# Sample attention with 32-column matmuls on four quarters of the output rows

## The chip, the cores and the metric

The kernel runs on the eight NeuronCores of one Trainium2 chip, each with its own program data and no exchange between them. The time is the device time of the slowest core, in microseconds (us).

## The reference, cut to what matters

One step of a layer with two gated branches. The change touches one piece: the forgetting attention of the 64 *sample* frames, 16 heads of 64, over 256 cached keys and the 64 new ones.

```python
def _fox_sample(q, k, v, logf, cache_k, cache_v, cache_logf):
    k_all = jnp.concatenate([cache_k.astype(k.dtype), k], axis=1)
    v_all = jnp.concatenate([cache_v.astype(v.dtype), v], axis=1)
    ...
    s = jnp.einsum('bqhd,bkhd->bhqk', q, k_all, preferred_element_type=jnp.float32) * scale
    s = s + (c_t[:, :, p_len:, None] - c_t[:, :, None, :])
    ...
    s = jnp.where(kpos[None, :] <= qpos[:, None], s, -jnp.inf)
    p = jax.nn.softmax(s, axis=-1)
    return jnp.einsum('bhqk,bkhd->bqhd', p.astype(v.dtype), v_all)
```

Everything else (projections, prompt attention over 1024 frames, the retention branch, merge, output projection, MLP) is the same before and after.

## The kernel before

Each core owns 128 prompt frames and 8 sample frames (OWN_S = 8), together 136 columns (M). Activations lie transposed: channels on the 128 partitions, frames along the free dimension. Weights come from memory in *units* of 128x1024 f32 through a ring of five slots (RING). SyncE issues the loads in one fixed order and waits before each until the unit five places earlier has been used up (semaphores spent). The order around the change is GA0..7, GB0, GB1, CK0, CK1 (cached keys), GB2..5, CV0, CV1 (cached values), GB6, GB7, then BA0..7 (branch projection), WO, UP, DN.

`own(u, o, rhs)` (its matmuls are recorded at L1353) multiplies one unit: eight matmuls of 128 weight columns by 136 frames, accumulated in one PSUM bank. GA and GB are gate projections of the own frames; they don't depend on the attention, and TensorE's program puts them between the attention's steps, so that ScalarE and VectorE can work meanwhile.

Each engine has an order written out by hand, and waits on semaphores. TensorE's order in the part in question:

1. Prompt values of the last head pair (L1660).
2. **Sample scores** (L1709, L1710). Heads come in eight pairs. The tile qb holds, for pair p, 128 columns that are zero except at the 16 rows of that pair (2 heads x 8 frames), so that all pairs can be accumulated into one 128x320 result in bank 3: row 16p + 8a + n is head 2p + a, frame n. For each pair: one matmul against the 64 new keys (k_s), one against the 256 cached keys (ring). Then the causal mask (L1714) and the forget sums (L1715).
3. GB2, GB3, GB4, while VectorE takes the row maximum (L1226), ScalarE the exponentials (L841) and VectorE scales the rows (L1232).
4. Three transposes of the probabilities (L1721), then GB5, while VectorE copies them into ps_t (L1266 to L1268).
5. **Sample values** (L1732, L1735). For each pair, 128 columns of values as weights and all 128 columns of ps_t streamed, in three steps (two cache tiles, then the new frames): 24 matmuls, each with a 128x128 result into banks 0 and 1, of which only 2 blocks of 64x8 are wanted. The last gives pv_done.
6. ScalarE copies the low 64 partitions' blocks of all pairs to o_fox (L851, semaphore o_low) and VectorE the high ones' (L1270, o_high), from a strided view of banks 0 and 1. Meanwhile TensorE does GB6 and GB7.
7. BA0 waits for o_low and o_high and streams o_fox.

Of the kernel before, what the change touches and what calls it, by code (L numbers as in the profile page):

```python
# [21 lines left out]
ACT = mybir.ActivationFunctionType  # L22
# [4 lines left out]
P = 128  # L27
D = 1024
DC = D // P
# [13 lines left out]
BANK = 512  # L43
HF, DF = 16, 64
# [159 lines left out]
def slot_of(u):  # L204
    return u % RING


def memory(nc):
# [4 lines left out]
    def place(name, shape, dt=F32):  # L213
        size = 4 * int(np.prod(shape[1:]))
        t = nc.alloc_sbuf_tensor_at(name, shape, dt, offset=at[0])
        at[0] += size + 31 & ~31
        tensors[name] = t
# [98 lines left out]
    place("es", [P, SKEYS]); place("ps_t", [P, 3, P]); place("o_step", [P, M])  # L316
# [5 lines left out]
def build(nc, ins, outs):  # L322
# [61 lines left out]
    o_inverse = sem("o_inverse")  # L384

    def wait_loaded(engine, u):
        engine.wait_ge(loaded[slot_of(u)], 16 * (u // RING + 1))
# [8 lines left out]
    def ring(u):  # L396
        return mem["ring"][:, slot_of(u), :]
# [23 lines left out]
    half = lambda a: slice(a * DF, (a + 1) * DF)  # L421
    pair_blocks = lambda g, t: (HOME[2 * g, t], HOME[2 * g + 1, t])
# [158 lines left out]
    def _(act):  # L581
# [223 lines left out]
        def merge_gate(o):  # L805
            wait_done(act, (U_GA + U_GB)[o])
            dst = mem["ga" if o < DC else "gb"][:, o % DC, :]
            nc.scalar.activation(dst, own_bank(O_GA + o), ACT.Sigmoid).then_inc(taken[(O_GA + o) % 3], 1)
# [39 lines left out]
        for o in range(DC + GB_FIRST, 2 * DC - 2):  # L848
            merge_gate(o)
        act.wait_ge(pv_done, PAIRS + 1)  # L850
        nc.scalar.activation(mem["o_fox"][half(0), :, OWN_P:M],  # L851
                             psum[half(0), 0:PAIRS * 144].rearrange("p (b n) -> p b n", n=144)[:, :, 0:OWN_S],
                             ACT.Copy).then_inc(o_low, 1)
        for o in range(2 * DC - 2, 2 * DC):
            merge_gate(o)
# [27 lines left out]
    def _(dve):  # L883
# [350 lines left out]
        for p in range(PAIRS):  # L1234
# [23 lines left out]
            for a in range(2):  # L1258
# [11 lines left out]
        nc.vector.tensor_copy(mem["o_fox"][half(1), :, OWN_P:M],  # L1270
                              psum[half(1), 0:PAIRS * 144].rearrange("p (b n) -> p b n", n=144)[:, :, OWN_S:2 * OWN_S])\
            .then_inc(o_high, 1)
# [66 lines left out]
    def _(pe):  # L1339
# [16 lines left out]
        def own(u, o, rhs, wait=None):  # L1356
            own_start(o)
            unit(u, own_bank(o), rhs, wait=wait).then_inc(spent[slot_of(u)], 1)
# [345 lines left out]
        for p in range(PAIRS):  # L1704
            u = U_CK[p // 4]
            if p % 4 == 0:
                wait_loaded(pe, u)
            q = mem["qb"][:, p * P:(p + 1) * P]
            mm(out[:, PAST:SKEYS], q, mem["k_s"][:, p, :], start=p == 0, stop=False, skip_group_check=True)  # L1709
            last = mm(out[:, 0:PAST], q, ring(u)[:, (p % 4) * PAST:(p % 4 + 1) * PAST], start=False, stop=False,  # L1710
                      skip_group_check=True)
            if p % 4 == 3:
                last.then_inc(spent[slot_of(u)], 1)
# [13 lines left out]
        for u in U_CV:  # L1727
            wait_loaded(pe, u)
        for p in range(PAIRS):
            pair = slice(p * P, (p + 1) * P)  # L1730
            for t in range(2):
                last = mm(bank(p // 4, P, (p % 4) * P), ring(U_CV[t])[:, pair], mem["ps_t"][:, t, :], start=t == 0, stop=False)  # L1732
                if p == PAIRS - 1:
                    last.then_inc(spent[slot_of(U_CV[t])], 1)
            last = mm(bank(p // 4, P, (p % 4) * P), mem["v_s"][:, pair], mem["ps_t"][:, 2, :], start=False, stop=True)  # L1735
        last.then_inc(pv_done, 1)
        for o in range(GB_FIRST + 4, DC):
            own(U_GB[o], O_GB + o, h_own)

# [169 lines left out]
```

## Time and profile before

| | us |
|---|---|
| median of 3 runs | 772.79 |
| lowest, highest run | 772.01, 774.0 |
| the profiled execution's own time | 770.93 |
| its span on core 0, the slowest | 769.1 |
| spans of the eight cores | 765.6 to 769.1 |

Granted TensorE clock: 0.997 to 0.999 of full speed on every core. Of core 0's span TensorE's matmuls cover 98%, VectorE 43%, ScalarE 27%, GpSimdE 11%. An f32 matmul appears in the profile as two records, each a weight load (PEld, LDWEIGHTS) and a stream (PE, MATMUL); records overlap, so the distance between starts tells the rate, and the ends are modelled.

### The profile page before, as it was taken

To read this page: it belongs to the slowest core of one execution; us is meant where nothing else is said; L and a number is where in the kernel's file an instruction comes from. 1 tells how busy PE (TensorE), PEld (TensorE's weight loads), DVE (VectorE), ACT (ScalarE), POOL (GpSimd) and SP (SyncE) were. 2 spreads that over 40 slices of the span, in tenths; PEclk is the share of its full clock that TensorE was granted. 3 is DMA by queue.
4 is the path that set the end of the run, shared out by engine and by line. 5 is a ranking of instruction groups with operands and counts; after the bars stand their busy time and mean duration, and the time that the engine had idled before them with its cause. 6 is when DMAs were issued, how large, how long until landed. Compare 5 with 4: busy or idle time off the path is not lost.

```text
span 769.1 us, 13395 instructions; the slowest of 8 cores (765.6 to 769.1 us)
## 1 busy us (share of the span) xinstructions
PE 756.8 (98%) x5719; PEld 747.5 (97%) x5719; DVE 329.2 (43%) x677; ACT 206.2 (27%) x412; POOL 87.8 (11%) x103
## 2 busy tenths in 40 slices
PE   9989999999999999999999999999999999999996
PEld 9989999999999899999999999999999999999996
DVE  5855313245785353334555644555433134332011
ACT  6711101022322122222444433435223301111000
POOL 0343323320001022001101101011020000000000
PEclk9999999999999999999999999999999999999999
DMA  8781525163204782384012112110146698888983
GB/s 267 240 263 55 140 81 159 62 197 100 85 32 145 257 281 83 114 281 131 4 55 68 59 53 66 55 60 17 49 140 204 220 289 275 291 279 278 293 284 129
DMA packets 33435, 118.07 MB, mean 154 GB/s; under 512 B 4296, under 2 KB 4872, under 8 KB 33376
## 3 DMA queue, kind: packets, MB, share of 16 engines
q1 hardware_dynamic: 30384, 109.01, 43.8%
q0 software_dynamic: 2272, 6.26, 2.5%
q10 hardware_dynamic: 720, 1.95, 1.0%
q8 instruction: 46, 0.75, 0.4%
q14 instruction: 13, 0.11, 0.0%
HBM read 114.76 MB, written 2.43 MB: 152 GB/s over the span
## 4 chain that ended last, share of the span: by engine, by line
PE 93%; DMA 4%; DVE 2%; ACT 1%; SPq 0%; issue 0%; DVEq 0%
PE psum L1353 39%; PE psum L1370 22%; PE psum L1592 12%; PE psum L1507 7%; DMA ring<-in_w_ret 2%; PE psum L1660 2%; PE psum L1471 2%; PE psum L1649 2%; DMA x<-in_x_t 1%; DVE rs L905 1%; PE psum L1642 1%; PE psum L1598 1%; PE psum L1639 1%; PE psum L1537 1%; PE psum L1710 1%; PE psum L1732 0%
## 5 line engine op out<-in xcount | busy, mean ns | idle before, releaser
L1370 PE MATMUL psum<-h,wk 128*128 128x384 f32 (+1 forms) x576 | 97.5, 329 | 0.0
L1370 PEld LDWEIGHTS psum<-h,wk 128*128 128x128 f32 x576 | 96.7, 188 | 0.3
L1592 PE MATMUL psum<-wv,h 128*128 128x256 f32 (+1 forms) x768 | 95.6, 284 | 0.0
L1353 PE MATMUL psum<-h_own,ring 128*128 128x136 f32 x768 | 92.6, 279 | 2.7 <-DMA ring<-in_w_ret 2.7
L1353 PEld LDWEIGHTS psum<-h_own,ring 128*128 128x128 f32 x768 | 90.7, 190 | 3.5 <-DVE q_raw L944 3.1
L1592 PEld LDWEIGHTS psum<-wv,h 128*128 128x128 f32 x768 | 93.4, 188 | 0.0
L1370 PE MATMUL psum<-h,w_hi 128*128 128x384 f32 (+1 forms) x288 | 70.7, 329 | 0.0
L1353 PE MATMUL psum<-u,ring 128*128 128x136 f32 x512 | 59.6, 279 | 0.0
L1353 PEld LDWEIGHTS psum<-u,ring 128*128 128x128 f32 x512 | 59.5, 190 | 0.0
L1353 PE MATMUL psum<-h,ring 128*128 128x136 f32 x480 | 55.9, 279 | 0.0
L1353 PEld LDWEIGHTS psum<-h,ring 128*128 128x128 f32 x480 | 55.7, 190 | 0.0
L1370 PEld LDWEIGHTS psum<-h,w_hi 128*128 128x128 f32 x288 | 50.5, 188 | 0.2
L1370 PE MATMUL psum<-h,w_lo 128*128 128x384 f32 (+1 forms) x144 | 47.1, 327 | 0.0
L568 POOL CAST k_st<-k_st 64x1024 fp32r<-64x1024 f32 x16 | 16.6, 1041 | 210.9 <-ACT k_st L758 210.4
L1507 PE MATMUL psum<-s_hi,hf_hi 128*128 128x384 f32 (+1 forms) x128 | 40.6, 317 | 0.0
L1180 DVE TENSOR_TENSOR k_st<-psum,k_st 64x384 fp32r<-64x384 f32 (+1 forms) x48 | 24.5, 511 | 35.3 <-ACT k_st L758 34.2
L1507 PE MATMUL psum<-s_hi,hf_lo 128*128 128x384 f32 (+1 forms) x128 | 39.6, 310 | 0.0
L1507 PE MATMUL psum<-s_lo,hf_hi 128*128 128x384 f32 (+1 forms) x128 | 39.6, 309 | 0.0
L758 ACT ACTIVATE k_st<-psum 64x384 fp32r<-64x384 f32 (+1 forms) x48 | 21.6, 451 | 57.3 <-PE psum L1370 56.7
L1353 PE MATMUL psum<-sh,ring 128*128 128x136 f32 x256 | 31.4, 279 | 1.5 <-DMA ring<-in_w_ret 1.5
L1353 PEld LDWEIGHTS psum<-sh,ring 128*128 128x128 f32 x256 | 30.7, 190 | 1.9 <-DMA ring<-in_w_ret 1.7
L1353 PE MATMUL psum<-ob,ring 128*128 128x136 f32 x256 | 30.2, 280 | 0.0
(264 smaller groups left out, 1106.0 us busy)
## 6 DMA issues: line engine op xcount, KB each, us to landing
ring<-in_w_common SPq DMA_DIRECT2D x125, 512.0 KB, 4.9
ring<-in_w_ret SPq DMA_DIRECT2D x66, 512.0 KB, 5.4
x<-in_x_t SPq DMA_DIRECT2D x7, 544.0 KB, 11.1
hf<-in_x_rows SPq DMA_DIRECT2D x6, 576.0 KB, 4.3
table<-in_table POOLq DMA_DIRECT2D x4, 512.0 KB, 3.9
hf<-in_x_rows ACTq DMA_DIRECT2D x2, 576.0 KB, 6.5
ring<-in_w_ret SPq DMA_DIRECT2D x4, 256.0 KB, 9.2
cos<-in_cos POOLq DMA_DIRECT2D x1, 544.0 KB, 4.2
```

Source lines behind the costliest of these rows:

```text
L568: nc.gpsimd.tensor_copy(mem["k_st"][half(a), a, 0, :], mem["k_st"][half(a), a, 1, :].bitcast(F32))\
L758: nc.scalar.activation(mem["k_st"][half(a), a, 1, t0:t0 + w], bank(s, w)[half(a)], ACT.Copy)\
L905: nc.vector.tensor_tensor(mem["rs"][:], mem["rs"][:] if c >= 2 else mem["sq"][:, 0, :], mem["sq"][:, c % 2, :], ALU.add)\
L1180: nc.vector.tensor_tensor(mem["k_st"][half(1 - a), a, 0, t0:t0 + w], bank(s, w)[half(a)], mem["k_st"][half(a), a, 1, t0:t0 + w].bitcast(F3 ...
L1353: last = mm(out, w[:, c * P:(c + 1) * P], rhs(c), start=start and c == 0, stop=stop and c == DC - 1)
L1370: last = mm(out, a[:, c, :], mem["h"][:, b, c, t0:t0 + w], start=(c == 0 and m == 0), stop=(c == DC - 1 and m == 2))
L1471: last = mm(bank(b, P, t * P), mem["k_rot"][:, a, t0:t0 + P], mem["q_rot"][:, 2 * i + a, 0:OWN_P], start=a == 0, stop=a == 1)
L1507: last = mm(out, a, b, start=(t == 0 and m == 0), stop=(t == TILES - 1 and m == 2))
L1537: last = mm(bank(3 + v, M), ring(state)[:, a * DV + v * P:a * DV + (v + 1) * P], mem["qd"][:, 2 * i + a, :], start=start and a == 0, stop= ...
L1592: last = mm(bank(b, n), mem["h"][:, k, c, t * P:(t + 1) * P], mem["wv"][:, a, c, 0:n], start=(c == 0 and m == 0), stop=(c == DC - 1 and m ...
L1649: last = nc.tensor.transpose(bank(3 + 2 * a + t // 4, P, (t % 4) * P), mem["e"][:, a, t * P:(t + 1) * P], mem["ident"][:])
L1660: last = mm(bank(7, 2 * P, 2 * P * a), mem["v"][:, HOME[p, t], a].rearrange("p m n -> p (m n)"), probs(a)[:, t].rearrange("p m n -> p (m n ...
```

## The change

**Scores.** For pair p only the 32 columns of qb that contain its 16 live ones are loaded as weights, quarter j = p // 2, and the result goes to partitions 32j to 32j + 31 of bank 3. Pairs 2j and 2j + 1 add up in the same quarter. The order becomes: even pairs' new keys for the four quarters, even pairs' cached keys, then the same for odd pairs. Both cached-key units are waited for at the start.

**Values.** Now the probabilities are the weights: 32 columns of ps_t (two pairs, quarter j) against the 256 value columns of these two pairs, result in partitions 32j to 32j + 31 and 256 columns of bank 0. Three steps by four quarters are 12 matmuls. The first step waits only for the first cached-value unit.

**Outputs.** The result now has frames on partitions. VectorE copies it to o_s (128x256, o_kept); TensorE, after GB6, transposes both halves into bank 1 (o_turned); ScalarE and VectorE copy the wanted blocks from there to o_fox. Then GB7. ScalarE's gate of GB6 now comes ahead of its copy.

```diff
+QUARTER = 32
...
+    quarter = lambda j: slice(j * QUARTER, (j + 1) * QUARTER)
+
+    def turned_out(a):
+
+        turned = psum[half(a), BANK:BANK + 2 * (P + 2 * OWN_S)].rearrange("p (e n) -> p e n", n=P + 2 * OWN_S)[:, :, 0:P]
+        return turned.rearrange("p e (j n) -> p e j n", n=QUARTER)[:, :, :, a * OWN_S:(a + 1) * OWN_S]
+
+    def sample_out(a):
+        return mem["o_fox"][half(a), :, OWN_P:M].rearrange("p (j e) n -> p e j n", e=2)
...
-        act.wait_ge(pv_done, PAIRS + 1)
-        nc.scalar.activation(mem["o_fox"][half(0), :, OWN_P:M],
-                             psum[half(0), 0:PAIRS * 144].rearrange("p (b n) -> p b n", n=144)[:, :, 0:OWN_S],
-                             ACT.Copy).then_inc(o_low, 1)
-        for o in range(2 * DC - 2, 2 * DC):
-            merge_gate(o)
+        merge_gate(2 * DC - 2)
+        act.wait_ge(o_turned, 1)
+        nc.scalar.activation(sample_out(0), turned_out(0), ACT.Copy).then_inc(o_low, 1)
+        merge_gate(2 * DC - 1)
...
-        nc.vector.tensor_copy(mem["o_fox"][half(1), :, OWN_P:M],
-                              psum[half(1), 0:PAIRS * 144].rearrange("p (b n) -> p b n", n=144)[:, :, OWN_S:2 * OWN_S])\
-            .then_inc(o_high, 1)
+        nc.vector.tensor_copy(mem["o_s"][:], bank(0, VW)).then_inc(o_kept, 1)
+        dve.wait_ge(o_turned, 1)
+        nc.vector.tensor_copy(sample_out(1), turned_out(1)).then_inc(o_high, 1)
...
-        for p in range(PAIRS):
-            u = U_CK[p // 4]
-            if p % 4 == 0:
-                wait_loaded(pe, u)
-            q = mem["qb"][:, p * P:(p + 1) * P]
-            mm(out[:, PAST:SKEYS], q, mem["k_s"][:, p, :], start=p == 0, stop=False, skip_group_check=True)
-            last = mm(out[:, 0:PAST], q, ring(u)[:, (p % 4) * PAST:(p % 4 + 1) * PAST], start=False, stop=False,
-                      skip_group_check=True)
-            if p % 4 == 3:
-                last.then_inc(spent[slot_of(u)], 1)
+        for u in U_CK:
+            wait_loaded(pe, u)
+        for odd in range(2):
+            for j in range(GROUPS):
+                p = 2 * j + odd
+                mm(out[quarter(j), PAST:SKEYS], mem["qb"][:, p * P:(p + 1) * P][:, quarter(j)], mem["k_s"][:, p, :],
+                   start=not odd, stop=False, skip_group_check=True)
+            for j in range(GROUPS):
+                p = 2 * j + odd
+                u = U_CK[p // 4]
+                last = mm(out[quarter(j), 0:PAST], mem["qb"][:, p * P:(p + 1) * P][:, quarter(j)],
+                          ring(u)[:, (p % 4) * PAST:(p % 4 + 1) * PAST], start=False, stop=False, skip_group_check=True)
+                if p % 4 == 3:
+                    last.then_inc(spent[slot_of(u)], 1)
...
-        for u in U_CV:
-            wait_loaded(pe, u)
-        for p in range(PAIRS):
-            pair = slice(p * P, (p + 1) * P)
-            for t in range(2):
-                last = mm(bank(p // 4, P, (p % 4) * P), ring(U_CV[t])[:, pair], mem["ps_t"][:, t, :], start=t == 0, stop=False)
-                if p == PAIRS - 1:
-                    last.then_inc(spent[slot_of(U_CV[t])], 1)
-            last = mm(bank(p // 4, P, (p % 4) * P), mem["v_s"][:, pair], mem["ps_t"][:, 2, :], start=False, stop=True)
-        last.then_inc(pv_done, 1)
-        for o in range(GB_FIRST + 4, DC):
+        for t in range(3):
+            if t < 2:
+                wait_loaded(pe, U_CV[t])
+            values = ring(U_CV[t]) if t < 2 else mem["v_s"][:]
+            for j in range(GROUPS):
+                last = mm(bank(0, VW)[quarter(j)], mem["ps_t"][:, t, quarter(j)], values[:, j * VW:(j + 1) * VW],
+                          start=t == 0, stop=t == 2)
+            last.then_inc(spent[slot_of(U_CV[t])] if t < 2 else pv_done, 1)
+        for o in range(GB_FIRST + 4, DC - 1):
             own(U_GB[o], O_GB + o, h_own)
+        pe.wait_ge(o_kept, 1)
+        for odd in range(2):
+            last = nc.tensor.transpose(bank(1, P, odd * P), mem["o_s"][:, odd * P:(odd + 1) * P], mem["ident"][:])
+        last.then_inc(o_turned, 1)
+        own(U_GB[DC - 1], O_GB + DC - 1, h_own)
```

TensorE at the sample scores, before: one row is one matmul instruction with its output, its inputs (moving, weights) and its output's size; pairs 0 to 2 of eight, and what precedes them.

```order
994 L1660 MATMUL psum<-probs_108,v 128x256 x8
995 L1660 MATMUL psum<-probs_106,v 128x256 x8
996 L1709 MATMUL psum<-k_s,qb 128x64
997 L1710 MATMUL psum<-ring,qb 128x256
998 L1709 MATMUL psum<-k_s,qb 128x64
999 L1710 MATMUL psum<-ring,qb 128x256
```

And in the changed kernel, the whole block up to the next unit:

```order
996 L1718 MATMUL psum<-k_s,qb 32x64 x4
997 L1723 MATMUL psum<-ring,qb 32x256 x4
998 L1718 MATMUL psum<-k_s,qb 32x64 x4
999 L1723 MATMUL psum<-ring,qb 32x256 x4
1000 L1727 MATMUL psum<-tri_s,ident 128x8
1001 L1728 MATMUL psum<-c_s,sel_r 128x320
1002 L1362 MATMUL psum<-h_own,ring 128x136 x24
```

The same 16 matmuls stand there, now in groups of four to four quarters, 32 rows each.

TensorE at the sample values, before (GB5, then the first two and the last of eight such pairs of rows, GB6 and GB7, and the branch projection):

```order
1017 L1353 MATMUL psum<-h_own,ring 128x136 x8
1018 L1732 MATMUL psum<-ps_t,ring 128x128 x2
1019 L1735 MATMUL psum<-ps_t,v_s 128x128
...
1032 L1732 MATMUL psum<-ps_t,ring 128x128 x2
1033 L1735 MATMUL psum<-ps_t,v_s 128x128
1034 L1353 MATMUL psum<-h_own,ring 128x136 x16
1035 L1353 MATMUL psum<-o_fox,ring 128x136 x64
```

And in the changed kernel:

```order
1005 L1362 MATMUL psum<-h_own,ring 128x136 x8
1006 L1745 MATMUL psum<-ring,ps_t 32x256 x8
1007 L1745 MATMUL psum<-v_s,ps_t 32x256 x4
1008 L1362 MATMUL psum<-h_own,ring 128x136 x8
1009 L1752 MATMUL psum<-ident,o_s 128x128 x2
1010 L1362 MATMUL psum<-h_own,ring 128x136 x8
1011 L1362 MATMUL psum<-o_fox,ring 128x136 x64
```

24 matmuls have become 12 of twice the moving columns, and two transposes stand between GB6 and GB7.

## Rows read from the trace of the kernel before

**Rows 1.** The page: busy us (share of the span) and instructions of each engine.

```profile
PE 756.8 (98%) x5719; PEld 747.5 (97%) x5719; DVE 329.2 (43%) x677; ACT 206.2 (27%) x412; POOL 87.8 (11%) x103
```

**Rows 2.** Waits of PE: engine line waited for: us in total, times, longest us.

```profile
PE psum L1353 <- DMA ring<-in_w_ret: 4.3, 3, 1.5
PE psum L1397 <- DVE eps L893: 1.1, 1, 1.1
PE psum L1774 <- ACT sq_o L863: 0.7, 1, 0.7
PE psum L1390 <- ACT h L619: 0.4, 1, 0.4
```

**Rows 3.** PE's timeline (start us, us), then four pieces of the chain.

```profile
590.79 0.33 PE L1709 MATMUL psum<-k_s,qb 128*128 128x64 f32 x2
...
596.03 0.28 PE L1714 MATMUL psum<-tri_s,ident 128*128 128x8 f32 x2
...
604.14 0.61 PE L1732 MATMUL psum<-ps_t,ring 128*128 128x128 f32 x4
...
609.50 3.87 PE L1353 MATMUL psum<-h_own,ring 128*128 128x136 f32 x32
613.21 14.99 PE L1353 MATMUL psum<-o_fox,ring 128*128 128x136 f32 x128
...
583.60 1.75 PE psum L1649 x16
...
590.96 0.17 PE psum L1709 x2
591.12 0.49 PE psum L1710 x2
...
602.12 0.33 PE psum L1721 x3
```

**Rows 4.** Stretches: length, busy us (x) of PE, PEld, DVE, ACT, POOL, PEclk, DMA share, GB/s.

```profile
590.00:600.00 10.00, 10.00 (x75) 9.58 (x75) 2.03 (x6) 3.23 (x5) 0.00 (x0) 1.00 0.57 168
604.14:609.50 5.36, 5.36 (x50) 5.36 (x49) 0.00 (x0) 0.29 (x1) 0.00 (x0) 1.00 0.60 205
620.00:640.00 20.00, 20.00 (x175) 20.00 (x175) 7.75 (x26) 1.90 (x6) 0.00 (x0) 1.00 0.91 296
640.00:660.00 20.00, 20.00 (x175) 20.00 (x174) 8.03 (x25) 2.90 (x12) 0.00 (x0) 1.00 0.89 282
```

**Rows 5.** Groups by form: xcount | busy us, mean ns of one | idle before.

```profile
L1353 PE MATMUL psum<-kdh,ring 128*128 128x256 f32 x64 | 14.5, 379 | 0.0
L1710 PE MATMUL psum<-ring,qb 128*128 128x256 f32 x16 | 5.2, 407 | 0.0
L1672 PEld LDWEIGHTS psum<-ident,zt 128*16 128x16 f32 x8 | 0.7, 90 | 0.1
L1478 PEld LDWEIGHTS psum<-q_rot,k_rot 128*64 128x64 f32 x16 | 1.2, 136 | 0.5
```

**Rows 6.** Timelines of PE and PEld at L1478, and the chain there.

```profile
70.06 0.40 PE L1478 MATMUL psum<-q_rot,k_rot 128*64 128x8 f32 x4
...
69.64 0.30 PEld L1471 LDWEIGHTS psum<-q_rot,k_rot 128*128 128x128 f32 x2
70.06 0.31 PEld L1478 LDWEIGHTS psum<-q_rot,k_rot 128*64 128x64 f32 x4
...
70.13 0.33 PE psum L1478 x4
```

**Rows 7.** ACT's and DVE's timelines: the copies after the transposes and the values.

```profile
609.70 0.22 ACT L851 ACTIVATE o_fox<-psum 64x64 f32<-64x64 f32 x1 [5.07 <-PE psum L1735]
...
602.72 0.42 DVE L1267 COPY ps_t<-psum 128x256 f32<-128x256 f32 x1
...
609.70 0.23 DVE L1270 COPY o_fox<-psum 64x64 f32<-64x64 f32 x1 [6.37 <-PE psum L1735]
```

**Rows 8.** Ring loads of SyncE, by stretch: duration ns, first and last start, time to landing.

```profile
L436 SPq DMA_DIRECT2D ring<-in_w_common x5: 327/328/328, 579.9 to 589.1; - x5
DMA to landing us min/median/max: 3.8/4.3/5.2
...
L436 SPq DMA_DIRECT2D ring<-in_w_common x3: 328/328/328, 600.3 to 604.3; - x3
DMA to landing us min/median/max: 4.5/5.2/5.8
...
L436 SPq DMA_DIRECT2D ring<-in_w_common x61: 327/328/777, 641.2 to 752.7; - x61
DMA to landing us min/median/max: 4.2/4.9/7.1
```

More of the change, by code:

```diff
@@ L315, in memory @@
     place("inv_o", [P, M])
-    place("es", [P, SKEYS]); place("ps_t", [P, 3, P]); place("o_step", [P, M])
+    place("es", [P, SKEYS]); place("ps_t", [P, 3, P]); place("o_step", [P, M]); place("o_s", [P, VW])
     assert at[0] <= h_end
@@ L383, in build @@
                                                  sem("y_out"))
-    o_inverse = sem("o_inverse")
+    o_inverse, o_kept, o_turned = sem("o_inverse"), sem("o_kept"), sem("o_turned")
     def wait_loaded(engine, u):
```

## The prediction

> **What bounds the kernel now.** I read the page's busy times first: TensorE's matmuls (PE) fill 756.8 us of a span of 769.1 us, the next engine 43% [rows 1]. The second view is the list of what TensorE sat idle for: four entries worth naming, 4.3 us of loads in an earlier stage, 1.1 us at the start, 0.7 and 0.4 us of small waits, and none in the part that the change touches [rows 2]. So TensorE's instruction stream is the time, and what an edit takes out of that stream at 590 to 610 us comes off the end, unless something that now hides behind it comes late. The granted clock there is 1.00, that is the upper level, 2.4 GHz [rows 4].
>
> The third view is the chain that ended last, beside TensorE's timeline of the same stretch. Everything in the chain from 580 to 640 us is TensorE. The timeline gives the two blocks that change: the sample scores run from 590.79 to 596.03 us, **5.24 us**, and the sample values from 604.14 to 609.50 us, **5.36 us** [rows 3]. Together 10.60 us, 1.4% of the span: that is all there is to win.
>
> The fourth view is the durations by form. An f32 matmul leaves two records, each a weight load (PEld) and a stream (PE): 8 matmuls of L1710 are 16 records [rows 5]. What counts is the pitch, start to start, not a record's own duration, since records overlap. It is 5.36 / 48 = 0.112 us for 128 moving columns (values). For 256 moving columns I take L1353 on kdh, 64 records in 14.5 us, 0.227 us, and the chain's 0.49 us for two records of L1710, less what they cover of the short ones' loads: **0.22 us** [rows 3, 5]. The pair of L1709 records before them takes 0.17 us [rows 3].
>
> **The change part by part, on TensorE.** The number of scores matmuls stays: 8 against the own keys (64 moving columns) and 8 against the cache (256), but each loads 32 weight columns and writes 32 output rows, and four neighbours write four different quarters. Values go from 24 matmuls of 128 moving columns to 12 of 256. Columns streamed in the values do not fall (24 x 128 = 12 x 256). So without any overlap between quarters little can be won; everything hangs on whether matmuls of different quarters run at the same time. No row of this trace has two neighbouring matmuls on different output quarters, so this has to be bounded from both sides.
>
> Prices. Short records: the nearest are the four of L1478, 64 weight columns and 8 moving ones: they start within 0.40 - 0.20 us, 0.065 us apart [rows 6]. I take 0.07 us as the least pitch of any narrow record, since the record that follows must also be issued. Entering and leaving the narrow shape: L1478's first load starts at 70.06 us, 0.3 us after the last wide one where 0.11 is usual, and the chain's share for all four is 0.33 us where 4 x 0.07 = 0.28 would do [rows 6]; between 0.05 and 0.2 us, I take 0.15 us for each of the two blocks. Two transposes: 16 take 1.75 us [rows 3], so 2 x 0.11 = 0.22 us.
>
> What overlaps? A matmul's two records go to the same quarter, and the second has to wait for the first's stream. If starts stay in program order, the next matmul's first record can run beside the second one of its predecessor, and no more. Then n matmuls in a row on changing quarters take n + 1 streams and not 2n. I take this case:
> - Scores: 16 short records x 0.07 = 1.12; two groups of four cache matmuls, 2 x 5 x 0.22 = 2.20; shape 0.15. Sum 3.47 us against 5.24: **-1.77 us**.
> - Values: 12 matmuls in one row, 13 x 0.22 = 2.86; shape 0.15; transposes 0.22. Sum 3.23 us against 5.36: **-2.13 us**.
> - Sum **-3.9 us**.
>
> The Trainium skill ("TensorE: Matmul & The Clock Gate", Part 3) says of packed matmuls that they start and end strictly in program order; by that rule the pairing above is what a two-record matmul gets. The same part lists 4 tiles at 3.07 times one; by that figure values would take about 5.3 / 3.07 + 0.37 = 2.1 us, an estimate, which is the full overlap below. No row here shows either.
>
> **The same change elsewhere.** ScalarE's and VectorE's direct copies into o_fox become: VectorE copies 128x256 out of PSUM (0.42 us by L1267), TensorE transposes, both engines copy (0.22 and 0.23 us by L851 and L1270) [rows 7]. TensorE waits for o_kept only after own unit GB6, 1.86 us of matmuls (two units take 3.71 us [rows 3]); VectorE starts 0.04 us after the values end and needs 0.42, so 1.4 us are to spare. The final copies lie behind GB7, another 1.86 us. What is queued behind the new waits is ScalarE's gate copy of GB7 and VectorE's product yb x gb, both of which need GB7 itself. Cost **0**; with the cover gone it would be 0.46 + 0.25 = 0.7 us. Scores now need both cache tiles at the start: the second of them is also the second of five loads that are issued at 579.9 to 589.1 us, when GA6 ends near 581.8, and they land in 3.8 to 5.2 us [rows 8], so it is there by 587.0, 3.8 us early. Cost 0.
>
> **The weight ring** is what could give the gain back. A load is issued when its slot's unit five places earlier is used up. In the steady state it has four units, 7.4 us; loads land in 4.2 to 7.1 us [rows 8], and SyncE mostly waits for slots. Shorter blocks narrow this. The tightest: GB6's load is issued when GB3 ends; before GB6 come GB4, GB5, three transposes (0.33 us) and the values: 3.71 + 0.33 + 3.23 = 7.3 us in my case, against 5.8 us, the longest of its neighbours [rows 8]. With full overlap it is 6.1 us: just enough. The values' first group frees its cache tile now before the others, which widens two later windows. Cost 0, at most some tenths in the case of full overlap. After that each unit has the old pitch, so the stretch behind (282 to 296 GB/s [rows 4]) moves as a whole.
>
> So: 769.1 - 3.9 = 765.2 us of span, 767.0 us for the profiled execution's own 770.9, and 772.8 - 3.9 = **768.9 us** for the median of the runs.
>
> **The rivals.**
> 1. *Full overlap.* Records of different quarters run side by side as fast as they are issued. Then scores take 32 x 0.07 + 0.15 = 2.39 us (-2.85), values 24 x 0.07 + 0.37 = 2.05 us (-3.31). Together -6.2: **766.6 us**. For it: L1478's pitch shows that records can follow each other far closer than their own 0.2 us. Against: both records of a matmul share a quarter.
> 2. *The change doesn't do what it says: no overlap.* Quarters are written one after another. Scores 16 x 0.07 + 16 x 0.22 + 0.15 = 4.79 us (-0.45), values 24 x 0.22 + 0.37 = 5.65 us (+0.29): -0.2, **772.6 us**. For it: every pitch of the trace is stream or load in full, the moving operand is read anew for each quarter, and the streams take two cycles of 2.4 GHz per f32 column (0.22 us for 256).
> 3. *Slower: the loads come out from behind the streams.* Now PEld is busy 5.36 of 5.36 us beside PE's 5.36 in the values [rows 4]: loads are hidden. If in the narrow shape a load had to wait for the stream before it, a wide record would cost load plus stream. The 16-column loads of L1672 take 0.09 us, the 64-column ones of L1478 0.14 [rows 5, 6], so 0.11 + 0.22 = 0.33 us, a short one 0.11 + 0.06 = 0.17. Scores 16 x 0.33 + 16 x 0.17 + 0.15 = 8.2 us, values 24 x 0.33 + 0.37 = 8.3 us: +5.9, **778.7 us**. It decides from a pitch p of the 40 wide records on: 40 p + 1.12 + 0.30 + 0.22 = 10.60 at p = 0.224 us, and over 0.3% slower above 0.28. Against: L1478's loads of 0.136 us start 0.06 us apart, so they do run beside others in a narrow shape [rows 6].
>
> The Trainium skill's same part says that a weight load overlaps a matmul in flight only when the two differ in row group, and all of these have all rows; by it rival 3 holds. The row of the values block above shows loads beside streams of the same rows at full width, so here the trace disagrees, and I keep only a small chance for the narrow shape. The skill's "TensorEngine Tiling (Array Packing)", Key Properties, says that a change of tiling mode drains the engine: by that rule each block pays on entering and leaving, and L1478's late start agrees.
>
> **How the numbers follow.** Pairwise overlap 0.42, full overlap 0.25, no overlap 0.24, slower 0.09. What a measurement of this kernel can tell from no change is about 0.3%, 2.3 us. The first two are faster by more: 0.67. No overlap is the same: 0.24. Slower: 0.09. The range leaves out the slow case and little else: from full overlap with the shape change at 0.05 us and some scatter, 766.0, to no overlap with 0.2 us on each of the four entries and exits and the same scatter, 773.3 us.
>
> **What would show it.** In the changed kernel's timeline: the narrow scores block 3.5 us (2.4 with full overlap, 4.8 without), the values 3.0 us before the transposes (1.8, 5.4); within a group of four, wide starts of neighbouring quarters near each other while the two records of one matmul stay 0.22 us apart. All units behind at 1.86 us with no idle time before them. If the blocks shrink and the span doesn't, a row of TensorE waiting for a ring load near GB6 or BA0, or for o_kept, would say so; a granted clock under 1.00 right behind the blocks would be a mechanism that I have not priced, since it holds at 1.00 in every stretch of [rows 4]. I am wrong on the main step if the pitch of wide records of different quarters is not half of 0.22 us.

## The result, and the profile after

| | before | changed |
|---|---|---|
| median of 6 runs, us | 773.69 | 769.71 |
| lowest run, us | 772.01 | 768.48 |
| the profiled execution's own time, us | 770.93 | 770.17 |
| its span, us | 769.1 (core 0) | 768.4 (core 4) |

The ratio is 0.9936, with a 95% interval from 0.9921 to 0.9952: 4.0 us faster by the medians, 5.0 by the ratio, 3.7 to 6.1 by its interval. One of the six runs of the changed kernel (787.57 us, two cores at a lower clock) is left out of the ratio. Forecast were 768.9 us and -3.9 us.

The total hides that two terms were badly mis-sized, in opposite directions. First the two blocks. TensorE's timeline of the changed kernel, core 4 (start us, us, operation; columns as in [rows 3]):

```profile
595.45 0.32 PE L1718 MATMUL psum<-k_s,qb 128*32 128x64 f32 x8
595.58 0.61 PE L1723 MATMUL psum<-ring,qb 128*32 128x256 f32 x8
596.01 0.29 PE L1718 MATMUL psum<-k_s,qb 128*32 128x64 f32 x8
596.12 0.61 PE L1723 MATMUL psum<-ring,qb 128*32 128x256 f32 x8
596.67 0.39 PE L1727 MATMUL psum<-tri_s,ident 128*128 128x8 f32 x2
...
604.98 1.07 PE L1745 MATMUL psum<-ring,ps_t 128*32 128x256 f32 x16
605.87 0.61 PE L1745 MATMUL psum<-v_s,ps_t 128*32 128x256 f32 x8
606.74 2.09 PE L1362 MATMUL psum<-h_own,ring 128*128 128x136 f32 x16 [0.26 <-DMA ring<-in_w_common]
608.66 0.38 PE L1752 MATMUL psum<-ident,o_s 128*128 128x128 f32 x2
608.92 2.09 PE L1362 MATMUL psum<-h_own,ring 128*128 128x136 f32 x16
611.34 15.07 PE L1362 MATMUL psum<-o_fox,ring 128*128 128x136 f32 x128 [0.33 <-DMA ring<-in_w_common]
```

The scores block takes 596.67 - 595.45 = **1.22 us** where it took 5.24 [rows 3] and 3.47 were forecast. The values block takes 606.74 - 0.26 - 604.98 = **1.50 us** up to the start of GB6's wait (1.43 us on cores that don't wait) where it took 5.36, and 3.01 were forecast before the transposes. Both are below even the rival with full overlap (2.39 and 1.83).

How that comes about is in two narrow stretches of L1745, the 16 records of the first two steps of the values. First the records in flight at 605.10 us, then at 605.26 us (count, duration ns min/median/max, first and last start):

```profile
L1745 PE MATMUL psum<-ring,ps_t x4: 403/403/403, 605.0 to 605.0; 128*32 128x256 f32 x4
...
L1745 PE MATMUL psum<-ring,ps_t x8: 379/391/403, 605.0 to 605.2; 128*32 128x256 f32 x8
```

Four records start together, and the next four 0.22 us later (a record's shown duration includes its way through the array, so two sets are in flight). A matmul's two records do stay 0.22 us apart; but the first records of all four quarters start before the second record of quarter 0, although it stands ahead of three of them in the program. So four quarters stream side by side, and 12 matmuls take 6 streams of 0.22 us.

The page shows the same from the outside: TensorE and its loads are busy 4.2 and 6.7 us less than in [rows 1].

```profile
PE 752.6 (98%) x5697; PEld 740.8 (96%) x5697; DVE 329.6 (43%) x678; ACT 205.6 (27%) x412; POOL 87.7 (11%) x103
```

Now the DMA loads of the ring (first and last start, time to landing). First the kernel before, core 4: the loads of GB6, GB7 and BA0, then those of BA0 to BA4.

```profile
L436 SPq DMA_DIRECT2D ring<-in_w_common x3: 327/328/328, 597.4 to 601.5; - x3
DMA to landing us min/median/max: 5.0/6.0/6.6
...
L436 SPq DMA_DIRECT2D ring<-in_w_common x5: 327/328/432, 601.5 to 610.5; - x5
DMA to landing us min/median/max: 3.7/5.0/5.3
```

And the changed kernel, core 4: GB6 and GB7, then BA0 to BA4.

```profile
L447 SPq DMA_DIRECT2D ring<-in_w_common x2: 327/328/328, 601.0 to 602.9; - x2
DMA to landing us min/median/max: 5.6/5.7/5.9
...
L447 SPq DMA_DIRECT2D ring<-in_w_common x5: 328/328/371, 605.1 to 611.0; - x5
DMA to landing us min/median/max: 6.1/7.2/8.3
```

BA0 to BA4, which landed in 3.7 to 5.3 us, now land in 6.1 to 8.3; they are issued closer together. GB6's load is not slower: over the eight cores it took 5.2 to 6.8 us before and takes 4.6 to 6.9 now. What shrank is the time from its issue to its use: 9.2 us before on every core, and 5.4 us now where TensorE doesn't wait for it. For GB7 it is 5.7 instead of 9.2, for BA0 6.1 instead of 8.9. So TensorE waits. Its waits over the whole run (us in total, times, longest us), core 4; the second row did not exist before [rows 2]:

```profile
PE psum L1362 <- DMA ring<-in_w_ret: 3.3, 2, 2.7
...
PE psum L1362 <- DMA ring<-in_w_common: 1.7, 3, 1.1
```

The table compares the same stretches in both profiled executions, mean of the eight cores, each measured from the first record of one block to the first of the next:

| stretch, us | before | changed | difference |
|---|---|---|---|
| start to scores | 589.27 | 591.94 | +2.67 |
| scores block | 5.23 | 1.24 | -3.99 |
| mask to values | 8.10 | 8.31 | +0.21 |
| values to first MLP matmul | 38.74 | 36.47 | -2.27 |
| first to last MLP matmul | 120.01 | 120.35 | +0.34 |
| last matmul to end | 5.97 | 6.02 | +0.05 |
| scores to end | 178.05 | 172.39 | **-5.66** |

In the fourth row the blocks alone would give -(5.36 - 1.43) + 0.22 = -3.7 us, so 1.4 us came back. The waits for in_w_common loads that fall in this row make 0.96 us of it in the mean of the cores; 0.2 us more fall among the MLP's units (core 4's wait of 1.1 us, at 651.86, is the largest). A stop also costs more than the idle time that the profile lists: before BA0 on core 4 it lists 0.33 us, while the next two records start 0.61 and 0.19 us behind their predecessors instead of 0.115, which is 0.57 us lost. That is the better part of what is left. What leaves the stream is 7.7 us; what reaches the end is 5.7.

The first row is nothing of the change's: before the scores both kernels run the same instructions. In the first trace of before the cores reach their first 64-column matmul (L1478) at 69.85 us in the mean, in the changed kernel's at 71.97; the other 0.55 us of the row arise between there and the scores. The profiled execution of before (770.93 us) was quicker than each of the six timed runs (772.01 and more), so it flatters the base. The next experiments check this.

### The profile page after: what moved, and what is told of

Its sections match the earlier page's. It is cut to its first block, busy times and chain, and to the rows that moved or that the text cites. A ratio compares the mean times of both kernels' runs of the same rounds, so it can differ in the third digit from the quotient of the medians.

```text
span 768.4 us, 13352 instructions; the slowest of 8 cores (760.1 to 768.4 us)
## 1 busy us (share of the span) xinstructions
PE 752.6 (98%) x5697; PEld 740.8 (96%) x5697; DVE 329.6 (43%) x678; ACT 205.6 (27%) x412; POOL 87.7 (11%) x103
## 4 chain that ended last, share of the span: by engine, by line
PE 90%; DMA 6%; DVE 2%; SPq 1%; ACT 1%; issue 0%; DVEq 0%
PE psum L1362 37%; PE psum L1379 22%; PE psum L1601 12%; PE psum L1516 7%; DMA ring<-in_w_ret 2%; PE psum L1669 2%; PE psum L1480 2%; PE psum L1658 2%; DMA ring<-in_w_common 2%; DMA x<-in_x_t 2%; DVE rs L914 1%; PE psum L1651 1%; PE psum L1607 1%; PE psum L1546 1%; PE psum L1648 1%
## 5 line engine op out<-in xcount | busy, mean ns | idle before, releaser
L1362 PE MATMUL psum<-h_own,ring 128*128 128x136 f32 x768 | 94.3, 282 | 3.0 <-DMA ring<-in_w_ret 2.7
L1362 PEld LDWEIGHTS psum<-h_own,ring 128*128 128x128 f32 x768 | 92.4, 193 | 4.2 <-issue 3.6
```

Of the source, the lines that this page charges most:

```text
L1362: last = mm(out, w[:, c * P:(c + 1) * P], rhs(c), start=start and c == 0, stop=stop and c == DC - 1)
```

## Experiments

They ran on two other chips. There the granted clock is 0.81 to 0.85 from 640 to 720 us in every trace, the kernel before's included (its median is 822.8 to 823.5 us on the second chip, 819.5 us on the third), so only kernels measured together are compared with each other. The four cores of one die have the lower mean clock of the two and set the time: cores 4 to 7 on the second chip (0.91 to 0.92 against 0.94), cores 0 to 3 on the third (0.92 to 0.93 against 0.94). "Stretch" is from the first record of the scores to the span's end, mean of eight cores. "Ring waits" are TensorE's waits for in_w_common loads from 580 to 670 us, mean of eight cores.

### The kernel before once more

> The kernel before once more, for a second trace of its first 70 us. In the two traces at hand the changed kernel reaches its first 64-column matmul 2.1 us later than the kernel before (mean of the eight cores: 72.0 against 69.9 us), in a part that the change does not touch. Theory A, scatter of the loads from one execution to the next: this trace may reach it anywhere from 69 to 73 us, while the stretch from the sample scores to the end stays at 172.1 us on every core within 0.2 us. Rival B, the change moves the early part too: this trace is again at 69.9 us, within 0.3.

The first 64-column matmul starts at 72.04 us in the mean, as in the changed kernel's first trace (71.97). In the eleven traces of the runs below it lies between 71.8 and 73.3 us, with the change or half of it. Rival B is out: the early 2.1 us are scatter from one execution to the next, and the first trace was a lucky one. The length of the stretch is 197.72 us on this chip, so the 172.1 us that were expected could not be checked. That figure was for full clock, and it runs only to TensorE's last matmul, 6 us before the end (178.05 - 5.97), as do the 168.2, 169.6 to 170.0 and 166.4 us expected below.

### One half at a time

Scores only: before, with the scores loop of the change.

```diff
-        for p in range(PAIRS):
...
+        for odd in range(2):
+            for j in range(GROUPS):
...
+                mm(out[quarter(j), PAST:SKEYS], mem["qb"][:, p * P:(p + 1) * P][:, quarter(j)], mem["k_s"][:, p, :],
```

> The new scores with the old values and the old way out. Theory A, quarters run side by side: the block takes 1.2 to 1.3 us in place of 5.2, the stretch from the scores to the end 168.2 us in place of 172.1, no wait for a ring load behind it (the values block still gives the loads 5.4 us), time -3.8 us, ratio 0.995. Rival C, the ring loses part of this half too: stretch 169 us or more, with waits for loads at GB5 or CV1.

Values only: the changed kernel, with before's scores loop put back.

```diff
-        for odd in range(2):
...
+        for p in range(PAIRS):
...
+            mm(out[:, PAST:SKEYS], q, mem["k_s"][:, p, :], start=p == 0, stop=False, skip_group_check=True)
```

> The old scores with the new values, transposes and copies. Theory A: the block takes 1.5 us and the transposes 0.22 in place of 5.4 us, so 3.6 us leave TensorE's stream; the loads of GB6, GB7 and BA0 now have 5.4 to 5.6 us in place of over 9 and land late, which gives back 1.0 to 1.5 us: stretch from the scores to the end 169.6 to 170.0 us in place of 172.1, time -2.3 us, ratio 0.997. Rival D, the given-back part belongs to the shape changes or to the wait for o_kept and not to loads: no idle time with a load as its cause, and a stretch of the same length.

> The changed kernel once more, with its own interval. Both theories of the two halves: 7.6 us leave the stream, 1.3 to 1.7 us come back as waits for ring loads, stretch from the scores to the end 166.4 us, and the time -5.7 us, ratio 0.9926, if the early part is scatter; -4.0 us or less, 0.995, if the early part is longer in every execution.

| | median, us | against before | scores block | stretch | ring waits |
|---|---|---|---|---|---|
| before | 823.01 | | 5.45 | 197.72 | none |
| scores only | 820.14 | -2.9 | 1.22 | 193.55 | 0.1 |
| values only | 820.25 | -2.8 | 5.25 | 194.62 | 0.5 |
| both | 818.06 | -5.0 | 1.23 | 190.34 | 0.6 |

By the stretch the halves add up: -4.2 and -3.1 make -7.3, both together -7.4 (one trace each). Expected were -3.9, -2.1 to -2.5 and -5.7, so all three stretches shrank by more. So neither half needs the other, and no further cost appears where both meet. Ring waits come with the values half, as Theory A had it: with before's values block the loads have time enough (two cores wait 0.4 and 0.2 us, for a cache tile), so rival C holds only for these crumbs, and rival D is out. The waits were 0.5 us and not the 1.0 to 1.5 expected. A lower clock doesn't explain this: in the trace with both halves cores 0 to 3 have a granted clock of 1.00 up to 629.7 us, behind their waits, and also wait only 0.6 us in the mean. Why there are fewer waits than on the first chip stays open. The changed kernel's time moved by 5.0 us, which lies between the two numbers expected and settles neither for full clock.

The times move less than the stretches (5.0 against 7.4 us). Part of the gap is that the time is that of the slowest core: over all executions cores 0 to 3 became 6.2 us shorter (mean of the four, median of the executions), cores 4 to 7, with the lower clock, 5.4 us. The rest is not explained; a stretch is from one trace each.

### Where does the overlap come from?

Same matmuls, other order, all of one quarter in a row:

```diff
-        for t in range(3):
-            if t < 2:
-                wait_loaded(pe, U_CV[t])
-            values = ring(U_CV[t]) if t < 2 else mem["v_s"][:]
-            for j in range(GROUPS):
+        for t in range(2):
+            wait_loaded(pe, U_CV[t])
+        for j in range(GROUPS):
+            for t in range(3):
+                values = ring(U_CV[t]) if t < 2 else mem["v_s"][:]
```

and the scores loops likewise with j outermost. In this kernel and the next both cached-value tiles are also waited for at the start and given back to the ring only near the end of the block.

> The changed kernel with the same matmuls in another order: all that go to one quarter follow each other, then the next quarter. Theory A, the gain is quarters running side by side: each quarter's records follow each other at 0.22 us (wide) and about 0.055 us (short), and only the seams between quarters overlap: scores block 3.7 to 4.4 us, values 4.6 to 5.5 us, so nearly all of the gain is gone, time against the kernel before -1 us or nothing. Rival E, the gain comes from the narrow weight loads alone and not from the order: blocks of 1.2 and 1.5 us as in the changed kernel.

Two quarters alternating, then the other two, in the values only:

```diff
+        for h in range(2):
+            for t in range(3):
+                values = ring(U_CV[t]) if t < 2 else mem["v_s"][:]
+                for j in (2 * h, 2 * h + 1):
```

> The changed kernel with values in another order: quarters 0 and 1 alternate through the three steps, then quarters 2 and 3; scores as changed. Theory A, each quarter has its own stream and they run side by side: two halves of six wide records per quarter, 2 x 6 x 0.22 = 2.6 us, with 0.15 of shape 2.8 us for the block, in place of 1.5. Rival F, the block is bound by the issue of records (24 at one pitch), not by streams: 1.5 us as in the changed kernel. By the strict pairing of my prediction it would be 2.9 us with four quarters as well, which the changed kernel's trace already excludes.

Every narrow matmul to quarter 0:

```diff
-                last = mm(bank(0, VW)[quarter(j)], mem["ps_t"][:, t, quarter(j)], values[:, j * VW:(j + 1) * VW],
-                          start=t == 0, stop=t == 2)
+                last = mm(bank(0, VW)[quarter(0)], mem["ps_t"][:, t, quarter(j)], values[:, j * VW:(j + 1) * VW],
+                          start=t == 0 and j == 0, stop=t == 2 and j == GROUPS - 1)
```

and the scores' outputs likewise. The result leaves out what belongs in the other three quarters.

> The changed kernel with every narrow matmul written to quarter 0, so that the other three quarters of scores and values are left out of the result. The same instructions, loads and streams otherwise. Theory A, only different quarters run side by side: 24 wide records at 0.22 us are 5.3 us for the values block, and 16 x 0.22 + 16 x 0.055 = 4.4 us for the scores block, as no overlap would have been in the changed kernel. Rival E, narrow weights alone make records cheap: under 3 us each.

One timeline row at each end of the blocks in the kernel with one quarter, core 0:

```profile
611.66 0.63 PE L1718 MATMUL psum<-k_s,qb 128*32 128x64 f32 x8
612.13 1.89 PE L1723 MATMUL psum<-ring,qb 128*32 128x256 f32 x8
...
616.12 0.39 PE L1727 MATMUL psum<-tri_s,ident 128*128 128x8 f32 x2
...
624.43 3.64 PE L1745 MATMUL psum<-ring,ps_t 128*32 128x256 f32 x16
627.91 1.89 PE L1745 MATMUL psum<-v_s,ps_t 128*32 128x256 f32 x8
629.73 2.12 PE L1362 MATMUL psum<-h_own,ring 128*128 128x136 f32 x16
```

Scores 616.12 - 611.66 = 4.46 us, values 629.73 - 624.43 = 5.30 us: the eight wide records follow each other at (1.89 - 0.38) / 7 = 0.22 us. That is the serial case to the tenth, and **shows** that different quarters are the cause and narrow weights are not (rival E is out). It isn't the place in the bank either: new keys and cached keys go to different columns of the result, and in one quarter they still follow one another. The instructions are the same as in the changed kernel, where the blocks take 1.2 and 1.4 us.

The orders in between, on cores that don't wait for a load there:

| order | scores block | values block | time against before, measured beside it |
|---|---|---|---|
| four quarters in turn (changed) | 1.2 | 1.43 | -5.0, -5.8 (second chip), -6.0 (third) |
| two in turn (values only) | 1.2 | 1.88 | -5.5 (second) |
| one quarter after the other | 2.0 | 2.80 | -4.8 (second) |
| all to quarter 0 | 4.5 | 5.30 | -2.8 (third) |

Here my Theory A missed: with one quarter after the other I expected 3.7 to 4.4 and 4.6 to 5.5 us, since a quarter's second record would hold up all that stands behind it. It does not. The records in flight in that kernel at 617.26, 617.45 and 617.65 us, core 0:

```profile
L1745 PE MATMUL psum<-ring,ps_t x1: 403/403/403, 617.1 to 617.1; 128*32 128x256 f32 x1
...
L1745 PE MATMUL psum<-ring,ps_t x2: 379/391/403, 617.1 to 617.4; 128*32 128x256 f32 x2
...
L1745 PE MATMUL psum<-ring,ps_t x3: 379/379/403, 617.4 to 617.6; 128*32 128x256 f32 x3
```

The first and second record of quarter 0 stream alone; at 617.6 us, with its third, another one starts, though quarter 0 has three more ahead of it in the program. It can only be quarter 1's. The scores of the same trace show it by line, since L1718 (new keys) comes ahead of L1723 (cached keys) in each quarter:

```profile
606.87 0.41 PE L1718 MATMUL psum<-k_s,qb 128*32 128x64 f32 x4
607.12 0.38 PE L1723 MATMUL psum<-ring,qb 128*32 128x256 f32 x1
607.12 0.41 PE L1718 MATMUL psum<-k_s,qb 128*32 128x64 f32 x4
607.33 0.42 PE L1723 MATMUL psum<-ring,qb 128*32 128x256 f32 x2
```

The second row of L1718 is quarter 1's, and it starts while cached-key records of quarter 0 still wait. So TensorE passes waiting records of a busy quarter and starts what is free, but only so many. In the scores quarter 1 starts with the fifth of quarter 0's eight records, in the values with the third of its six: three wait each time. With two quarters in turn it passes six, three of quarter 0 and three of quarter 1; that kernel's values at 621.10 us, core 1:

```profile
L1746 PE MATMUL psum<-ring,ps_t x6: 379/379/403, 620.8 to 621.1; 128*32 128x256 f32 x6
```

These are the second and third records of quarters 0 and 1 and the first ones of quarters 2 and 3. So the limit isn't one number for all quarters together. All three blocks fit up to three waiting records for each quarter, and the lengths follow: the next quarter starts 0.46 us behind the one before it (617.14, 617.60, 618.06 and 618.53 us), so one after the other takes 1.43 + 3 x 0.46 = 2.8 us, and two in turn 1.43 + 0.46 = 1.9. That is a rule read off these runs; none was made to test it. With 1.88 us both Theory A (2.8) and rival F (1.5) missed for two quarters in turn.

The times of this table are no sums of the blocks. One quarter for all costs the stream 7.1 us more than the changed kernel, and the time only 816.69 - 813.52 = 3.2 us; it is 2.8 us under before, where the blocks with the transposes save 0.6. The difference lies in the die with the lower clock. Over all executions cores 4 to 7 (0.94) take 802.2 us with one quarter, 796.5 with the change and 802.8 before: 5.7 us more than with the change, and 0.6 less than before, as the blocks have it. Cores 0 to 3, which set the time, take 812.6, 809.3 and 815.1 us. What happens there no run tells. The granted clock of single stretches is no explanation. The same core, two kernels measured together, by stretch (length, busy us (x) of PE, PEld, DVE, ACT and POOL, clock, DMA share, GB/s); first the one with one quarter:

```profile
600.00:610.00 10.00, 10.00 (x89) 10.00 (x89) 2.86 (x5) 3.44 (x9) 0.00 (x0) 1.00 0.67 235
620.00:630.00 10.00, 10.00 (x66) 7.13 (x65) 0.94 (x4) 1.60 (x6) 0.00 (x0) 1.00 0.78 252
```

and the changed one:

```profile
600.00:610.00 10.00, 10.00 (x80) 10.00 (x79) 4.14 (x8) 5.03 (x12) 0.00 (x0) 0.87 0.71 202
620.00:630.00 10.00, 10.00 (x92) 8.96 (x92) 1.43 (x5) 2.12 (x8) 0.00 (x0) 0.92 0.91 299
```

The changed kernel has 0.87 and 0.92 where the other has 1.00. But the first stretch lies ahead of the scores in both (they start at 611.66 us with one quarter, at 615.0 with the change), where both run the same instructions. So this difference comes from one execution to the next, or from something that the change doesn't touch, and one trace each can't say more.

### Can the ring's share be had back?

The four cache tiles (keys and values) get a place of their own, in memory that the MLP uses only later, and leave the ring:

```diff
+    place("caches", [P, 4, D])
+    at[0] = cache_at
     place("u", [P, DFF // P, M]); ...
...
+            if u in U_GB[1:3]:
+                n = U_GB.index(u) - 1
+                if not n:
+                    sp.wait_ge(k_kept, 2 * PAIRS)
+                for i in (2 * n, 2 * n + 1):
+                    sp.dma_start(mem["caches"][:, i, :], ins["w_common"][CACHE_ROW + i]).then_inc(cached[i], 16)
```

> The changed kernel with the four cache tiles (cached keys and values) loaded to a place of their own and not through the ring; all else is the same work. The loads of GB6, GB7 and BA0 then no longer wait for slots that the shortened blocks free late. Theory A, waits for ring loads give back 1.3 us of the gain: the idle times before GB6, GB7 and BA0 go, stretch from the start of the values to the first MLP matmul 35.1 us where the changed kernel has 36.5 on a chip at full clock, time -1.3 us against the changed kernel. Rival G, the loads were late since the DMA engines were full, not since they were issued late: the waits stay or move a few units on, and the stretch stays within 0.3 us.

> The changed kernel on the same chip, to stand beside the kernel with the cache tiles in their own place. Theory A: slower than that one by 1.3 us; rival G: no difference beyond 0.3 us. Against the kernel before, -5.0 to -5.7 us.

> The kernel with the cache tiles in their own place, a second time, since the first two samples lay 0.3 us apart and on a chip whose granted clock falls to 0.8 to 0.9 in the last 170 us. Theory A, waits for ring loads cost what they last: again no wait for a load between 590 and 660 us, and 0.5 us (throttled) to 1.3 us (full clock) faster than the changed kernel. Rival G, what is won there is lost behind it: no difference beyond 0.3 us.

> The changed kernel beside the three others of this call. Stretch from the scores to the end 172.4 us at full clock, 190.3 us on a throttled chip; waits for ring loads behind the values block in most of the eight cores, 0.6 us (throttled) or 1.2 us (full clock) in the mean.

| | median, us | range | stretch | values to MLP | ring waits |
|---|---|---|---|---|---|
| changed, second chip | 817.00 | 815.78 to 879.27 | 190.32 | 40.60 | 0.6 |
| own place, second chip | 816.72 | 815.94 to 872.36 | 190.45 | 40.12 | 0.0 |
| changed, third chip | 813.52 | 812.51 to 814.34 | 190.57 | 40.71 | 0.5 |
| own place, third chip | 812.06 | 811.48 to 812.88 | 190.11 | 39.99 | 0.05 |

The waits are gone in both (one core of sixteen waits 0.4 us). The loads are no faster for it: on the second chip GB6's lands in 5.7 to 9.8 us, where the changed kernel's took 4.6 to 6.8 there, but it is issued 12.8 us and more ahead of its use. So late issue was the cause of the waits, and rival G's first half is out. The stretch from the values to the MLP is 0.5 and 0.7 us shorter, about as long as the waits were. The time is less clear. On the third chip it moves by -1.5 us, with ranges that hardly overlap, which is three times the waits and more than either theory expected there; the stretch in the trace is only 0.5 us shorter. On the second chip it is -0.3 us, as rival G has it; there the MLP behind is 0.6 us longer in that trace. So the waits are explained, and what the change of place is worth in time isn't settled. With the kernel before at 819.49 us on the third chip this version is the fastest of all, 7.4 us under before. That it is worth 1.3 us at full clock was not seen.

### The cover of the transposes

```diff
-        for o in range(GB_FIRST + 4, DC - 1):
+        for o in range(GB_FIRST + 4, DC):
             own(U_GB[o], O_GB + o, h_own)
         pe.wait_ge(o_kept, 1)
...
-        own(U_GB[DC - 1], O_GB + DC - 1, h_own)
```

with ScalarE's copy behind its last gate as well.

> The changed kernel with the two transposes and the copies to o_fox behind GB7 and not between GB6 and GB7. It tests the price that the prediction named for the lost cover: TensorE then waits 0.25 us and more for the copies before the branch projection; o_kept is long there. Theory A: a gap of 0.3 to 0.6 us before the first matmul on o_fox with a copy as its cause, time +0.3 to +0.6 us against the changed kernel. Rival H: the gap falls together with the wait for the load of BA0 and costs less, 0 to 0.2 us.

Core 0's timeline of that kernel, behind GB7:

```profile
626.01 0.44 PE L1752 MATMUL psum<-ident,o_s 128*128 128x128 f32 x2
626.92 8.49 PE L1362 MATMUL psum<-o_fox,ring 128*128 128x136 f32 x59 [0.47 <-ACT o_fox L864]
```

The gap is there on seven cores, 0.5 us each, and is what the cover hides. On the eighth it falls together with a wait of 2.8 us for a ring load, as rival H has it; two other cores wait for a load elsewhere. The time, 814.16 us against 813.52, is in the expected direction, but with 4 and 8 runs and ranges that overlap it is inconclusive.

## Why the prediction was right, and where it was wrong

- **The bound.** "What an edit takes out of that stream at 590 to 610 us comes off the end, unless something that now hides behind it comes late" held, both halves of it: 7.7 us left the stream, and 2.0 of them came back, most of it since the ring's loads came late.
- **The overlap: the step that failed.** "If starts stay in program order, the next matmul's first record can run beside the second one of its predecessor, and no more. ... n matmuls in a row on changing quarters take n + 1 streams." The records' starts do not stay in the program's order across quarters; the first records of four quarters start within 0.03 us of each other, ahead of quarter 0's second. 12 values matmuls took 1.43 us and not 3.01, the scores block 1.22 and not 3.47. That the Trainium skill ("TensorE: Matmul & The Clock Gate", Part 3) has matmuls start and end strictly in program order I took as support. In the changed kernel whole matmuls do start in that order, and only their second records don't; with one quarter after the other whole matmuls of quarter 1 start ahead of quarter 0's (607.12 against 607.33 us), and there the trace does not agree. Its 3.07 for four tiles, which is for tiles of rows, pointed the right way: here four column quarters were 5.30 / 1.43 = 3.7 times as fast as one. The likeliest case should have been rival 1, and its price was too high as well.
- **The floor of 0.07 us a record.** Taken from four records of one and the same quarter (L1478, 0.065 us). Eight short records here start within 0.32 - 0.22 = 0.1 us, and wide ones four at a time. The floor belongs to one quarter, and there it is (0.63 - 0.22) / 7 = 0.06 us, by the kernel with one quarter.
- **The shape change, 0.15 us a block.** Right in size: the values block is 6 x 0.22 = 1.32 us of streams in 1.43, and mask to values is 0.21 us longer, which is the way out of the scores block.
- **The ring: "Cost 0, at most some tenths in the case of full overlap".** Mis-sized: 1.2 us of waits at full clock; with what a stop costs besides they are most of the 2.0 us that came back. The window of GB6's load was worked out as 7.3 us with a 3.2 us block; with 1.4 us it is 3.71 + 0.33 + 1.43 = 5.5 us, and the trace has 5.4. Against this stood 5.8 us for the landing, read on one core; in that same trace of before GB6's load took 5.2 to 6.8 us on the eight. So even the 6.1 us worked out for full overlap were not enough on every core. GB7's and BA0's loads were also slower to land than before (6.1 instead of 5.5 us, 6.2 instead of 4.8, means of the cores), with windows of 5.7 and 6.1 us.
- **ScalarE, VectorE, the cover.** Right: VectorE's copy runs from 606.55 to 606.97 us, the transposes start at 608.66, and TensorE waits for neither o_kept nor the copies in any core; uncovered it costs 0.5 us (0.7 forecast).
- **The sum.** Blocks -7.7 instead of -3.9 with the transposes; given back 2.0 instead of 0. That the measured -4.0 us agrees with the forecast -3.9 is luck: a gain twice as large was partly handed back, and the medians of few runs came out low. The ratio says -5.0, the stretch -5.7 (both inside -3.7 to -6.1), and the three comparisons on the other chips -5.0, -5.8 and -6.0.
- **The rivals.** No overlap is excluded by the trace and is what one quarter for all shows (4.5 and 5.3 us against the 4.79 and 5.65 worked out for it, transposes included in the latter). Loads out from behind the streams: the 32-column loads take 0.11 us each as forecast, but run beside streams; excluded.

## What to carry to other kernels

Small products that fill only a part of the output rows are worth splitting into column quarters and issuing in turn, quarter by quarter: here two blocks of 10.6 us became 2.7. The order matters by a factor of two (1.4 against 2.8 us), the shape alone by nothing (5.3 us). When a stretch between loads gets shorter, work out the windows of the ring anew with the block's lower bound, not its likely length, and with the slowest landing of all cores, not of one. Tiles that are needed only once can leave the ring; here that took the waits away, and the time moved by 0.3 and 1.5 us.

## What the hardware showed that was not expected

- Four f32 matmuls with 32 weight columns and 256 moving ones, each to its own 32 output rows, run side by side at full rate: 0.22 us for four records, as for one (1.43 us for 24, against 5.30 us when all go to one quarter).
- A record that waits for its quarter does not hold up those behind it for other quarters, as long as no more than three wait for one quarter (so far as these three orders show): with six records a quarter in a row, 2.80 us instead of 5.30.
- Loads of 512 KB that are issued closer together land later: BA0 to BA4 in 3.7 to 5.3 us before and in 6.1 to 8.3 us with the change (core 4), when the block among them lost 3.9 us.
- A stop of TensorE costs more than its listed idle time: 0.57 us where 0.33 are listed (before BA0, core 4).
